# A two-layer diffusion step with product-key experts on eight cores: 192 keys in layer 0 in place of 256, selections and masks made on the chip, layer 1's first tiles on another signal

**Profiler page.** How to read it: one execution, slowest core, us unless ns; L and a number is a source line. 1 busy time by engine, 2 the same in 40 slices (tenths; PEclk the granted TensorE clock), 3 DMA queues, 4 the chain that set the end, 5 groups by cost and what they waited for, 6 DMA issues and landing times.

```text
span 842.8 us, 7662 instructions; the slowest of 8 cores (804.9 to 842.8 us)
## 1 busy us (share of the span) xinstructions
PE 618.5 (73%) x2278; PEld 318.2 (38%) x2278; DVE 502.7 (60%) x1202; ACT 280.9 (33%) x799; POOL 306.9 (36%) x272
## 2 busy tenths in 40 slices
PE   1489988676778887877777776678787766766675
PEld 0368877553224332422222222257675420101120
DVE  3733682835565776666766744462465587667844
ACT  1221231323234343434343433241122343434343
POOL 4100093132343444344544444020094344444530
PEclk9999999878899999999999999989787986576686
DMA  8999999999999999999999999899999899999994
GB/s 258 335 330 336 335 330 343 332 344 374 370 371 371 392 383 385 384 387 381 397 368 399 387 395 358 308 320 368 322 315 412 330 422 420 420 421 422 421 421 174
DMA packets 43035, 306.39 MB, mean 364 GB/s; under 512 B 4977, under 2 KB 5105, under 8 KB 6258
## 3 DMA queue, kind: packets, MB, share of 16 engines
q0 software_dynamic: 29152, 207.11, 63.5%
q1 hardware_dynamic: 13328, 96.61, 33.2%
q10 hardware_dynamic: 514, 2.19, 0.8%
HBM read 304.57 MB, written 1.31 MB: 363 GB/s over the span
## 4 chain that ended last, share of the span: by engine, by line
DMA 50%; PE 26%; DVE 10%; issue 5%; ACT 5%; POOL 3%; SPq 0%; POOLq 0%; DVEq 0%; PEldq 0%
DMA gring<-in_uv_dram,idx 23%; DMA gring_mix<-in_uv_dram,idx 21%; PE ps L547 7%; PE ps L718 7%; DMA wring<-in_ada_t_dram 4%; DVE wring L943 3%; PE ps L645 2%; DMA wring<-in_in_t_dram 2%; PE ps L676 2%; PE ps L576 2%; DVE gring_mix L1202 1%; DVE gring L1202 1%; ACT diag L905 1%; POOL gring L476 1%; PE ps L497 1%
## 5 line engine op out<-in xcount | busy, mean ns | idle before, releaser
L718 PE MATMUL ps<-gring,diag 128*128 128x512 f32 (+1 forms) x480 | 227.2, 721 | 93.0 <-ACT diag L905 92.9
L1202 DVE CUSTOM_DVE_ANT_0 gring<-gring,h 128x1024 f32<-128x1024 f32 x120 | 147.4, 1229 | 133.8 <-DMA gring<-in_uv_dram,idx 133.2
L476 POOL DMA_INDIRECT gring<-in_uv_dram,idx x120 | 141.5, 1179 | 202.4 <-PE ps L718 158.8
L718 PE MATMUL ps<-gring_mix,diag 128*128 128x512 f32 (+1 forms) x288 | 132.5, 721 | 47.2 <-ACT diag L905 46.7
L718 PEld LDWEIGHTS ps<-gring,diag 128*128 128x128 f32 (+1 forms) x480 | 67.9, 189 | 248.0 <-ACT diag L905 199.8
L943 DVE CUSTOM_DVE_ANT_0 wring<-wring,c_b 128x1024 f32<-128x1024 f32 x96 | 116.8, 1245 | 52.8 <-DMA wring<-in_ada_t_dram 52.5
L899 ACT ACTIVATE act_h<-hid 128x1 f32<-128x1 f32 x192 | 38.9, 203 | 298.6 <-DVE hid L1202 298.3
L476 POOL DMA_INDIRECT gring_mix<-in_uv_dram,idx x72 | 87.0, 1209 | 105.5 <-PE ps L718 94.2
L1202 DVE CUSTOM_DVE_ANT_0 gring_mix<-gring_mix,h 128x1024 f32<-128x1024 f32 x72 | 88.7, 1233 | 60.9 <-DMA gring_mix<-in_uv_dram,idx 60.3
L718 PEld LDWEIGHTS ps<-gring_mix,diag 128*128 128x128 f32 (+1 forms) x288 | 40.0, 187 | 133.9 <-ACT diag L905 105.4
L547 PE MATMUL ps<-hT,wring 128*128 128x128 f32 (+4 forms) x512 | 78.1, 310 | 6.2 <-DMA wring<-in_in_t_dram 3.7
(11 more groups left out here) (170 smaller groups left out, 568.1 us busy)
## 6 DMA issues: line engine op xcount, KB each, us to landing
wring<-in_ada_t_dram SPq DMA_DIRECT2D x48, 1024.0 KB, 20.7
wring<-in_in_t_dram SPq DMA_DIRECT2D x20, 1024.0 KB, 15.8
wring<-in_q_t_dram SPq DMA_DIRECT2D x16, 1024.0 KB, 13.0
wring<-in_out_t_dram SPq DMA_DIRECT2D x8, 1024.0 KB
sk<-in_sk_t_dram POOLq DMA_DIRECT2D x2, 1024.0 KB, 16.4
gring<-in_uv_dram,idx POOLq DMA_INDIRECT x120, 15.9
gring_mix<-in_uv_dram,idx POOLq DMA_INDIRECT x72, 15.8
xs<-in_x_n_dram ACTq DMA_DIRECT2D x1, 1024.0 KB, 17.5
```

What stands on the lines that cost most here:

```text
L476: pool.indirect_dma_start(slot(R)[0:NROW[l]], None, uv, bass.IndirectOffsetOnAxis(ap=idx[0:NROW[l], r:r + 1], axis=0), bounds_check=DEPTH ...
L718: last = mm(sums(l, half), diag[0:n_row, R % DIAGS, 0:n_own], slot(R)[0:n_row, D + half * 512:D + (half + 1) * 512], start=r == 0, stop=r ...
L1202: V.tensor_tensor_reduce(slot(R)[0:n_row, 0:D], slot(R)[0:n_row, 0:D], h2[0:n_row], 1.0, 0.0, ALU.mult, ALU.add, hid[0:n_row, r:r + 1]).th ...
```

**Timings so far.**

| | before |
|---|---|
| time, median of 3 runs | 847.2 us (845.78 to 850.45) |
| profiled execution's own time | 844.63 us |
| its span on the slowest core, core 0 | 842.8 us |
| spans of all cores | 842.8, 806.1, 827.5, 841.9, 840.4, 804.9, 840.5, 834.7 us |
| PE, DVE, ACT, POOL busy | 618.5, 502.7, 280.9, 306.9 us |
| bytes moved, mean rate | 306.39 MB, 364 GB/s |
| of the chain that ended last | DMA 50%, PE 26%, DVE 10% |

**Reference program.**

```python
def _layer(x, mods, params, attend):
    g1, g2, w_in_l, conv_l, pool_w_l, pool_s_l, w_out_l, wq_l, sk_l, u_l, v_l = params
    sh1, sc1, gt1, sh2, sc2, gt2 = mods            # six slices of silu(c) @ w_ada + b_ada
    h = _rmsnorm(x, g1) * (1 + sc1) + sh1
    a_in, a_b, a_c, p_in, q, k, v = jnp.split(h @ w_in_l, IN_SPLITS, axis=-1)
    y_attn, ctx_kv = attend(q, k, v)
    y = jnp.concatenate([_short_conv(a_in, a_b, a_c, conv_l),
                         _multi_pool(p_in, pool_w_l, pool_s_l),
                         y_attn], axis=-1)
    x = x + gt1 * (y @ w_out_l)
    h = _rmsnorm(x, g2) * (1 + sc2) + sh2
    x = x + gt2 * _peer(h, wq_l, sk_l, u_l, v_l)
    return x, ctx_kv

def _peer(x, w_q, sub_keys, u, v):
    q = (xt @ w_q).reshape(T, PEER_HEADS, 2, PEER_HALF)
    s = jnp.einsum('thpd,hpkd->thpk', q, sub_keys)
    sv, si = lax.top_k(s, PEER_TOPK)                # 16 of 128 keys in each half
    ...
    top, f = lax.top_k(cand, PEER_TOPK)             # 16 of the 256 sums: 16 experts of 16384 a head
    ...
    def _chunk(args):
        xc, ec, gc = args
        h = jax.nn.gelu(jnp.einsum('tkd,td->tk', u[ec], xc))
        return jnp.einsum('tk,tkd->td', gc * h, v[ec])
```

**Change tried.** Three things change. First, a latent core keeps only those input tokens of layer 0 that its own tokens' windows and halos reach, 192 at most, in blocks of 128 and 64 (`IN_BLOCK`), in place of all 256; a context core has 128 tokens and 64 empty places. The input, the bias table, the transposes, the K projection and the scores are cut to 192 keys, and the V projection keeps its two blocks, the second on 64 partitions. Second, the one-hot matrices, masks and counts are no longer in `consts`, which falls to 160 columns. A table of two rows (`marks_n`) holds for each one-hot column the number of its row and for masks and counts their values for either half of the partitions; TensorE spreads both rows over the partitions, VectorE compares them with each partition's number, and ScalarE copies the masks and counts. Third, layer 1's first input tile is issued when TensorE has summed all of layer 0's rounds but four, and not when VectorE has dotted all but two.

```diff
@@ -52,7 +52,9 @@
 NCT = tuple(4 * c for c in SEG_C)
 SEG_W = (48, 31)
 NSEG = tuple(4 * w for w in SEG_W)
-NKEY = tuple(P * b for b in NBK)
+
+IN_BLOCK = ((P, 64), (P,))
+NKEY = tuple(sum(b) for b in IN_BLOCK)
 KEYS = tuple(n + PAST for n in NKEY)
 HCOLS = max(k + s for k, s in zip(NKEY, NSEG))
...
@@ -72,13 +74,22 @@
 V_B, V_G1, V_G2, V_PS, V_CONV, NVEC = 0, 48, 56, 64, 66, 72
-CONSTS = {}
-NCONST = 0
-for _name, _n in (("ident", P), ("pair", NCT[1]), ("sel0", NBK[0] * NSEG[0]),
-                  ("sel1", NSEG[1]), ("own1", NCT[1]), ("rows0", NCT[0]), ("back0", NCT[0]), ("rows1", NCT[1]), ("mask0", NSEG[0]), ("mask1", NSEG[1]), ("rcnt0", 2 * NCT[0]), ("rcnt1", 2 * NCT[1]),
-                  ("iota", TOPK), ("eps", 1), ("cached", 1), ("skip0", 1), ("skip1", 1), ("store", 5 * DEPTH)):
+
+
+CONSTS, ONES, SAME = {}, {}, {}
+NCONST = NONES = NSAME = 0
+for _name, _n in (("ident", P), ("iota", TOPK), ("eps", 1), ("cached", 1), ("skip0", 1), ("skip1", 1), ("store", 5 * DEPTH),
+                  ("number", 1), ("in_half", 1)):
     CONSTS[_name] = (NCONST, _n)
     NCONST += _n
+for _name, _n in (("sel0", NBK[0] * NSEG[0]), ("sel1", NSEG[1]), ("own1", NCT[1]), ("rows0", NCT[0]), ("back0", NCT[0]),
+                  ("rows1", NCT[1]), ("pair", NCT[1])):
+    ONES[_name] = (NONES, _n)
+    NONES += _n
+for _name, _n in (("mask0", NSEG[0]), ("mask1", NSEG[1]), ("rcnt0", 2 * NCT[0]), ("rcnt1", 2 * NCT[1])):
+    SAME[_name] = (NSAME, _n)
+    NSAME += _n
+NMARKS = NONES + NSAME + P
...
@@ -243,8 +259,10 @@
         return gring[:, i] if i < GR_OWN else gring_mix[:, i - GR_OWN]
     def const(name):
-        first, n = CONSTS[name]
-        return cst[:, first:first + n]
+        for tile, names in ((cst, CONSTS), (ones_cst, ONES), (same_cst, SAME)):
+            if name in names:
+                first, n = names[name]
+                return tile[:, first:first + n]
     ident = const("ident")
     S = lambda name, per=0: Signal(nc, ctx, name, per)
...
@@ -359,8 +378,7 @@
                 else:
                     sp.wait_ge(w_used.sem, ordinal[old])
             if tile == ("in", 1, 0):
-
-                sp.wait_ge(u_dot.sem, rnd(0, ROUNDS[0] - 2))
+                sp.wait_ge(v_mm.sem, rnd(0, ROUNDS[0] - 4))
             sp.dma_start(wring[:, n % WR], tile_source(*tile)).then_inc(w_ld[n % WR].sem, 16)
         sp.wait_ge(fin_rdy.sem, 1)
...
@@ -486,8 +505,19 @@
         for half in range(2):
             last = mm(ps[:, half], hid[0:1, 0:P], h2[0:1, half * 512:(half + 1) * 512], start=True, stop=True)
         last.then_inc(c_mm.sem, 1)
+
+        pe.wait_ge(marks_ld.sem, 16)
+        row = xn[0:2].rearrange("p b n -> p (b n)")
+        lower_upper = row[:, NONES + NSAME:NMARKS]
+        for bank, first, n in ((2, 0, NONES), (4, NONES, NSAME)):
+            for m in range(0, n, 512):
+                w = min(512, n - m)
+                last = mm(ps[:, bank + m // 512, 0:w], lower_upper, row[:, first + m:first + m + w], start=True, stop=True)
+        last.then_inc(marks_mm.sem, 1)
         pe.wait_ge(silu_rdy.sem, 1)
         pe.wait_ge(cst_ld.sem, 16)
+        pe.wait_ge(ones_made.sem, 2)
+        pe.wait_ge(same_made.sem, 1)
         pj = [0]
         def gate_row(l, column, mods_done):
...
@@ -516,10 +546,10 @@
                     free = htd_evac if k % 2 else hta_evac
                     pe.wait_ge(free.sem, free.at(l, 1))
                 bank = ps[:, ht_bank(l, k)]
-                for b in range(NBK[l]):
-                    turn(bank[:, b * P:(b + 1) * P], xn[:, b, k * P:(k + 1) * P], ident)
-                for b in range(NBK[l]):
-                    last = mm(bank[:, n_key:n_key + n_seg], xn[:, b, k * P:(k + 1) * P], sel[:, b],
+                for b, n in enumerate(IN_BLOCK[l]):
+                    turn(bank[:, b * P:b * P + n], xn[0:n, b, k * P:(k + 1) * P], ident[0:n, 0:n])
+                for b, n in enumerate(IN_BLOCK[l]):
+                    last = mm(bank[:, n_key:n_key + n_seg], xn[0:n, b, k * P:(k + 1) * P], sel[0:n, b],
                               start=b == 0, stop=b == NBK[l] - 1)
                 last.then_inc(ht_mm.sem, 1)
             pe.wait_ge(hta_evac.sem, hta_evac.at(l, KC // 2))
...
@@ -570,10 +600,10 @@
                 tile_used()
             for j in range(4, 6):
                 w = weight("in", j)
-                for b in range(NBK[l]):
+                for b, n in enumerate(IN_BLOCK[l]):
                     out = bank_for(i)
                     for k in range(KC):
-                        last = mm(out[:, 0:TCOLS], hT[:, k, b * P:(b + 1) * P], w[:, k], start=k == 0, stop=k == KC - 1)
+                        last = mm(out[0:n, 0:TCOLS], hT[:, k, b * P:b * P + n], w[:, k], start=k == 0, stop=k == KC - 1)
                     last.then_inc(pj_mm.sem, 1)
                     i += 1
                     pj[0] += 1
...
@@ -605,8 +635,9 @@
                     pe.wait_ge(pr_rdy.sem, pr_rdy.at(l, m + 1))
                     if m >= 2:
                         pe.wait_ge(t_evac.sem, t_evac.at(l, m - 1))
-                    for b in range(KEYS[l] // P):
-                        last = turn(ps[:, 2 + m % 2, b * n_own:(b + 1) * n_own], pr[0:n_own, m % 2, b * P:(b + 1) * P],
+                    for b, n_in in enumerate(IN_BLOCK[l] + (PAST,)):
+                        first = sum(IN_BLOCK[l][:b])
+                        last = turn(ps[0:n_in, 2 + m % 2, b * n_own:(b + 1) * n_own], pr[0:n_own, m % 2, first:first + n_in],
                                     ident[0:n_own, 0:n_own])
                     last.then_inc(t_mm.sem, 1)
                 if n >= 2:
@@ -617,9 +648,9 @@
                         pe.wait_ge(o_evac.sem, o_evac.at(l, m - 1))
                     if m == 0:
                         pe.wait_ge(xc_evac.sem, xc_evac.at(l, 1))
-                    values = [vN[:, b, cols] for b in range(NBK[l])] + [cv[:, cols]]
+                    values = [vN[0:n_in, b, cols] for b, n_in in enumerate(IN_BLOCK[l])] + [cv[:, cols]]
                     for b, value in enumerate(values):
-                        last = mm(ps[part_, m % 2, 0:n_own], value, prT[:, m % 2, b, 0:n_own],
+                        last = mm(ps[part_, m % 2, 0:n_own], value, prT[0:value.shape[0], m % 2, b, 0:n_own],
                                   start=b == 0, stop=b == len(values) - 1)
                     last.then_inc(o_mm.sem, 1)
...
@@ -754,11 +785,15 @@
     def _(act):
         A = nc.scalar.activation
         act.dma_start(h2[0:1], c_row).then_inc(c_ld.sem, 16)
+        act.dma_start(xn[0:2].rearrange("p b n -> p (b n)")[:, 0:NMARKS], marks_n).then_inc(marks_ld.sem, 16)
         act.dma_start(vec[:], vecs).then_inc(vec_ld.sem, 16)
-        act.dma_start(xs[:], x_n).then_inc(x_ld.sem, 16)
+        act.dma_start(xs[:, 0], x_n[0:P]).then_inc(x_ld.sem, 16)
+        act.dma_start(xs[0:IN_BLOCK[0][1], 1], x_n[P:NKEY[0]]).then_inc(x_ld.sem, 16)
         act.dma_start(cst[:], consts).then_inc(cst_ld.sem, 16)
         act.wait_ge(c_mm.sem, 1)
         A(c_b[:], ps[:, 0:2].rearrange("p a n -> p (a n)"), ACT.Silu).then_inc(silu_rdy.sem, 1)
+        act.wait_ge(marks_mm.sem, 1)
+        nc.scalar.copy(same_cst[:], ps[:, 4:6].rearrange("p a n -> p (a n)")[:, 0:NSAME]).then_inc(same_made.sem, 1)
         act.wait_ge(cst_ld.sem, 16)
         act.wait_ge(vec_ld.sem, 16)
         pj = [0]
...
@@ -1052,19 +1089,27 @@
             chain.then(V.scalar_tensor_tensor(expert[0:n, cols], keys[:, 0:m], float(NK), keys[:, m:2 * m], ALU.mult, ALU.add))
             V.tensor_scalar(idx[0:n, cols], expert[0:n, cols], const(f"skip{l}")[0:n], None, ALU.add).then_inc(idx_rdy.sem, 1)
+        V.memset(stat[:, 0:2], 1.0)
         V.memset(hid[0:1, 0:P], 1.0).then_inc(ones_rdy.sem, 1)
         dve.wait_ge(silu_rdy.sem, 1)
         for j in ADA_NORM1[:BEFORE_X]:
             modulate(0, j, 0)
             modulate(0, j, 1)
+        dve.wait_ge(cst_ld.sem, 16)
+        dve.wait_ge(marks_mm.sem, 1)
+        alone = ONES["pair"][0]
+        spread = ps[:, 2:4].rearrange("p a n -> p (a n)")
+        V.tensor_scalar(ones_cst[:, 0:alone], spread[:, 0:alone], const("number"), None, ALU.is_equal).then_inc(ones_made.sem, 1)
+        V.tensor_scalar(ones_cst[:, alone:NONES], spread[:, alone:NONES], const("in_half"), None, ALU.is_equal) \
+            .then_inc(ones_made.sem, 1)
         pj = [0]
         for l in range(DEPTH):
             n_own, n_row, n_key, n_seg = NCT[l], NROW[l], NKEY[l], NSEG[l]
             if l == 0:
-                dve.wait_ge(x_ld.sem, 16)
-            for b in range(NBK[l]):
-                last = mean_square(xs[:, b], xn[:, b], stat[:, b:b + 1])
+                dve.wait_ge(x_ld.sem, 32)
+            for b, n in enumerate(IN_BLOCK[l]):
+                last = mean_square(xs[0:n, b], xn[0:n, b], stat[0:n, b:b + 1])
             last.then_inc(sq_rdy.sem, 1)
             if l == 0:
                 modulate(0, BEFORE_X, 0)
...
@@ -1076,7 +1121,7 @@
                     modulate(0, j, 1)
```

(79 more changed lines are left out.)

**Outcome.** Slower: a run takes 1.0% more time than it did.

The changed kernel took 857.07 us (median of 6 runs, 853.82 to 857.74), beside 847.46 us for the kernel before on the same chip. The ratio is 1.0103, with a 95% interval of 1.0076 to 1.0130: slower by 1%. On core 6, the slowest of the profiled execution, the span grew from 840.5 to 854.5 us.

What follows compares the result with a forecast made beforehand. Transfers were taken to bound the kernel through layer 0's first stage and gathers; 4.0 us of bytes, 1 of TensorE and 0.5 of earlier tiles made 5.5 us, 847.2 to 841.7 us, 8 in 10 between 836.5 and 847.0.

Steps and rivals of the forecast that it cites:

- I price the change by bytes: Layer 0's first stage and gathers: queues full, so 1.36 MB fewer bytes at 337 GB/s save 4.0 us.
- the 0.83 MB: Start of layer 0: constants shrink from 907 KB to 80 KB plus 14 KB of rows, part of the 4.0 us.
- the signal: Layer 1's first tiles issue at 540.2 us, not 543.8, 3.6 us ahead; counted as 0.5 us of gain.
- 1.6 us of bytes: Layer 0's bias table and x_n each lose 256 KB with 192 keys; part of the 4.0 us.
- 1 us of TensorE: Layer 0's K projections save 3.6 us, scores and turns some 2; gathers start sooner but share full queues: 1 us counted.
- The two compares on VectorE: Added VectorE work, about 1 us, placed where it waits for tiles anyway, so counted as 0.
- The rival with layer 1's tiles in front of the last gathers: Early tiles hold layer 0's sum back up to 11.8 us, less 3.6 and 4.0: 851.4 us; slower overall given 0.07.

**Why the prediction was wrong.**

The forecast was 841.7 us, 5.5 us faster; the kernel took 857.1 us, 1.03% slower.

**The main cause.** The second block of layer 0's input went from 128 to 64 partitions, and the loop over its eight channel blocks goes back and forth between contractions over 128 and over 64 partitions. At each change TensorE's next weight load waits (0.12 to 0.44 us) where it used to overlap, and TensorE does not reach its full speed in the stretch. Eight turns (transposes) and selections (multiplications with a one-hot matrix) took 20.6 us in place of 9.0 on core 6. With those alone padded to 128 partitions, and all else of the change kept, the kernel ran at 0.9935 of the kernel before (0.9915 to 0.9955) in place of 1.0103. With the same 64-partition multiplications put one behind the other, so that the count changed 3 times and not 31, it ran at 0.9925 (0.9904 to 0.9945).

**How the 11.6 us divide.** A block takes 1.74 us before TensorE speeds up and 0.87 us after, in the kernel before; in the changed kernel it takes 2.57 us throughout. The loads that no longer overlap are 2.57 - 1.74 = 0.83 us a block, 6.6 us in all. The other 5 us are the higher speed that never came. The split is an estimate, as the waits would be shorter at the higher speed. The kernel before needed 1.74 us for a block at first and 0.87 us later; that is just the ratio of the two levels, 1.2 and 2.4 GHz, though the granted clock reads 1.00 in both. That the changed kernel was still at the lower level behind the stretch shows in the next two steps: picking the own rows of x took 7.52 us there and 4.05 us with the turns padded, and its first K projection took 7.73 us where the second, of the same shape, took 5.44. The Trainium skill, "TensorE: Matmul & The Clock Gate", section "What's actually happening", has these two speeds, the lower one when idle and the higher one when TensorE is kept busy. The trace agrees on the order: TensorE had waited some 20 us for the norm, began low, and rose where its multiplications ran back to back (in the kernel before, with padding and in the other order). It did not rise in the 20.6 us in which the count kept changing.

**How 11.6 us of TensorE became 14 us on core 6.** The turns had ended at 39.3 us and hid behind the modulation, so that the own rows of x began at 43.78 us; now they begin at 53.30 us, 9.5 later. They run at the low speed too (7.52 us, not 5.34), and the first projection starts 11.7 us later, at 60.75 us. The chain that ended last runs through TensorE almost without a break from 31.8 to 97.7 us, so this delay is passed on; the attention scores start 10.8 us later than before (98.09 against 87.26 us). SyncE reloads a buffer of the weight ring only when its tile has been used: the first reload behind the projections came at 68.6 us and not at 56.35, and in between the DMA engines ran dry, 0.55 of 60 to 80 us in place of 0.99. How much of the last 3 us the late tiles added was not taken apart. The first gather of expert rows moved from 168.9 to 183.1 us on core 6 and from 168.6 to 178.0 on core 0, and the spans grew by just about that, 14.0 and 9.0 us.

**"I price the change by bytes": the step that failed.** The prediction argued that the transfer queues are full, so that TensorE's chain in layer 0 is a matter of about 1 us, and it sized only the columns taken out of that chain. The slow turns and selections alone lengthened that chain by 11.6 us, and the first gather came 9.4 us later on core 0 and 14.2 us later on core 6. Nor did full queues hide the chain where they stayed full. With layer 0 put back to 256 keys, all else as changed, the first gather came at 169.2 and 171.7 us (cores 0 and 6), with 192 keys and the turns and selections padded at 163.8 and 165.4 us, on the same chip and with a DMA share of 0.99 to 1.01 from 60 to 80 us in all four. The ratio fell with it, from 1.0004 to 0.9935. That is 5.8 us, where the 512 KB between these two kernels are 1.6 us at 337 GB/s.

And I took 64 partitions as free, as the columns of a multiplication do not change with them. The diff showed `0:n` on the contraction of the turns and selections in the path that I had quoted, and I did not ask what it does. The trace of the kernel before could have warned me. In its attention on core 6, a turn over 128 partitions (L609) is followed by the scores over 64 (L594, L595), and the load at the change comes after a gap, at the higher speed a shorter one:

```profile
94.90 0.31 PEld L609 LDWEIGHTS ps<-cst,pr 128*128 128x128 f32 x3 [0.58 <-DVE pr L1117]
95.38 0.29 PEld L594 LDWEIGHTS ps<-kT,qT 64*128 64x128 f32 x2 [0.17 <-issue]
95.70 0.40 PEld L595 LDWEIGHTS ps<-ckT,qT 64*128 64x128 f32 x2
```

**The sum, without the miss, came out in total, and part of that is luck.** The kernel with turns and selections padded to 128 partitions gained 0.65% (0.45 to 0.85), or 5.5 us on 847, where 5.5 were forecast. The parts do not agree. The smaller constants, the on-chip selections and the new signal together gained nothing (1.0004 with layer 0 put back to 256 keys), where the forecast has 2.5 us for the 0.83 MB and 0.5 us for the signal. Going from 256 to 192 keys gained 5.8 us (an estimate from the two ratios, with an interval of about 3.4 to 8.1), where the forecast has 1.6 us of bytes and 1 us of TensorE. Two errors of about 3 us cancelled.

**"The two compares on VectorE, about 1 us where it waits for tiles anyway: 0": too low.** These comparisons make the one-hot matrices. They stand behind the constants, whose 80 KB landed 20.1 us after their issue on core 6, little sooner than 907 KB had (23.4 us); why so late was not tested. The norm's sum of squares now stands behind the comparisons (24.70 us, not 21.41), and the turns began 1.5 us later (31.80 against 30.27 us) in the changed kernel and 3.0 us later with 256 keys.

**The rival with layer 1's tiles in front of the last gathers** (851.4 us) was on the right side for the wrong reason. Its 11.8 us for four gathers of 1 MB would be 12.4 us at the 337 GB/s of the other terms, which changes little. With layer 1's first tiles back on the signal of before, the kernel still took 1.0145 of the time before (1.0112 to 1.0178). The tiles did start earlier, by 3.0 us on core 0 of the changed kernel (554.6 us, where the old signal would have come at 557.6), but the 0.5 us that I gave this is neither shown nor refuted.

**What to carry to other kernels.**

When a diff shrinks the partitions that some matrix multiplications contract over, look at which ones stand next to each other: alternating 128 and 64 cost more than the smaller block saved, and zero rows or another order kept the saving without the cost, at the price of a memset or of nothing. A DMA share of 1.00 does not price the chain beside it at zero: here the span followed the first gather almost one to one, and the first gather followed TensorE. And after a wait of some 20 us TensorE began at the lower speed in every run here and stayed there while the gaps lasted, so that small gaps were paid twice.

**What the runs showed of the hardware.**

- A weight load did not overlap when the count of contracted partitions changed between 128 and 64: a gap of 0.12 to 0.44 us at the lower speed, and 0.17 us at the higher one in the attention of the kernel before. Among equal counts, 128 or 64, the loads of the turns and selections followed without a gap; sixteen of 64 partitions took 2.57 us. The Trainium skill, "TensorE: Matmul & The Clock Gate", section "The mechanism" of Part 3, says in one line that weight loads overlap with running multiplications only when their groups of rows differ, and in another that a load is also pulled ahead when it goes to the background weight buffer. The traces here disagree with the first line and can be read by the second: loads over the same 128 or the same 64 partitions overlapped. What ended the overlap was the change of the count. It may not be the only change that does: in that attention a load of 64 columns behind loads of 128, all over 128 partitions, came after 0.17 us too (at 99.35 us on core 6).
- The granted clock read 1.00 while TensorE ran at half its speed: durations in the timeline showed the level, 1.74 against 0.87 us from one block to the next in the kernel before.
